# Hybrid decoder block: another order of work and another use of buffers in the first chunk

## The diff under test

In chunk 0 alone:

- The input units run in the order blocks 2, 3, 0, 4, 1, 5, 6, so the first `xr` units come before the `gel` units, and the blocks are loaded in that order. Five PSUM banks are taken in turn instead of two.
- VectorE copies each raw gate out of PSUM (`gcp`); ScalarE applies the eight gelus to the copies in one group later on.
- The running tile of each recurrent unit (`acc`) is in the third x buffer, X[2], with a place for each of the eight, instead of three rotating tiles. Its first tap is a `tensor_scalar` on VectorE, instead of an `Identity` activation on ScalarE. The gate product is also written to X[2]. Chunk 2's x is loaded once this is used.
- Squares of y, of the convolution and of chunk 1's x stand late in the order, and so do the gate products.
- Blocks 0 and 1 (the gate weights) stay in `mring0` and `mring1` for chunk 1. Blocks 7 to 9 go to `mring2`, `fring0` and `fring1`, and MLP blocks 0 and 1 to `fring2` and `fring3`. MLP blocks 2 and 3 are loaded after the last output-projection unit. Chunk 1's x is loaded later.

The third `exp` of a unit gets its own semaphore, `a_e3`, and stands later in chunk 0's order.

```diff
+ORDER = [("gel", j) for j in range(8)] + SEQ20
+POS = {u: n for n, u in enumerate(ORDER)}
+FIRST = ORDER[8:16] + ORDER[0:4] + ORDER[16:20] + ORDER[4:8] + ORDER[20:28]
+FIRST_CASTS = (2, 3, 0, 4, 1, 5, 6)
+NTH = [{u: n for n, u in enumerate(FIRST)}] + [POS] * (NC - 1)
+USED = [1 + max(NTH[0][u] for u in ORDER[4 * b:4 * b + 4]) for b in range(7)]
+TURN = [(0, 1, 5, 6, 7)] + [(0, 1)] * (NC - 1)
...
-        gelu_unit(18.0 + 1.8 * k, 0, k)
+        put(70.0 + 0.7 * k, "gelu", 0, k)
...
-    base = 35.0
+    base = 22.0
...
-            if c == 0 and kind == "xr":
-                now += 5.5
-            elif c == 0 and kind == "wo" and i == 0:
-                now = at["xr", 7] + 36.0
+            if c == 0 and kind == "wo" and i == 0:
+                now = base + 94.0
...
+            elif kind == "xr" and c == 0:
...
+                u = 32.0 + 7.4 * i + 7.6 * (i >= 6)
+                put(u - 3.5, "xrb", c, i)
+                put(u - 1.5, "bd", c, i)
...
+                put(u + 9.2, "exp3", c, i)
+                put(u + 9.0, "st2", c, i)
...
+                put(max(u + 11.1, 77.0 + 1.3 * i), "y", c, i)
+                put(max(u + 12.3, 92.5 + 0.8 * i), "sqR", c, i)
...
+                    for k in range(8):
+                        put(u + 15.5 + 0.9 * k, "sqA", c + 1, k)
...
-                put(45.0 + m, "ldX", 1, m)
-                put(base + 5.0 + m, "ldX", 2, m)
+                put(70.0 + 0.2 * m, "ldX", 1, m)
+                put(base - 24.0 + m, "ldX", 2, m)
...
         def mix_in(n):
-            if n < 3:
-                return mring[n], d_m1[n], 16
-            if n < 7:
-                return fring[n - 3], d_m1[n], 16
-            slot = (n - 7) % NMIX
             if n < 10:
-                return mring[slot], d_m1[n], 16
-            return mring[slot], d_mr[slot], 16 * ((n - 10) // NMIX + 1)
+                return (mring + fring + [mring[2], fring[0], fring[1]])[n], d_m1[n], 16
+            slot = (n - 10) % NMIX
+            if n < 12:
+                return mring[slot], d_m1[n - 10], 16
+            return mring[slot], d_mr[slot], 16 * ((n - 10) // NMIX + (slot == 2))
 
         def mlp_in(n):
-            slot = n % NMLP
+            slot = (n + 2) % NMLP
...
+        def lru_tiles(c, i):
+            if c == 0:
+                return X[2][:, i, :], X[2][:, i, :]
+            return acc_t[(8 * c + i) % NACC][:], gl[:, i, :]
+
+        def win_bank(c, n):
+            return banks[TURN[c][n % len(TURN[c])]]
...
+                        if c == 2:
+                            e.wait_ge(v_ysR, 8)
                         e.dma_start(out=X[c % 3][:, 2 * i:2 * i + 2, :], in_=x_d[c][:, 2 * i:2 * i + 2, :]).then_inc(d_x[c % 3][i], 16)
...
                     elif kind == "gelu":
+                        if c == 0:
+                            e.wait_ge(v_gcp, i + 1)
+                            act(gl[:, i, :], gl[:, i, :], AF.Gelu_apprx_tanh).then_inc(a_gel, 1)
+                            continue
...
+                    elif kind == "gcp":
+                        n = NTH[0]["gel", i]
+                        e.wait_ge(p_win, n + 1)
+                        e.tensor_copy(out=gl[:, i, :], in_=win_bank(0, n)[:]).then_inc(v_gcp, 1)
                     elif kind == "taps":
                         J = 8 * c + i
-                        xh, acc = xh_t[i % NXH], acc_t[J % NACC][:]
-                        e.wait_ge(a_tap, J + 1)
+                        xh, acc = xh_t[i % NXH], lru_tiles(c, i)[0]
+                        if c == 0:
+                            e.wait_ge(a_xh, i + 1)
+                            e.tensor_scalar(out=acc, in0=xh[:, 3:515], scalar1=pv[:, PV_RW + 24 + i:PV_RW + 25 + i],
+                                            scalar2=pv[:, PV_RB + i:PV_RB + i + 1], op0=ALU.mult, op1=ALU.add).then_inc(v_t0, 1)
...
                 def first_mlp(n):
 
-                    if n < NMLP:
-                        e.wait_ge(p_win, 4 * (n + 3) + 4)
-                        e.wait_ge(d_cast[n + 3], 16)
+                    if n < 2:
+                        e.wait_ge(p_win, USED[n + 5])
+                        e.wait_ge(d_cast[n + 5], 16)
+                    elif n < NMLP:
+                        e.wait_ge(p_wo, 8)
+                        e.wait_ge(d_cast[n + 6], 16)
...
-                for n in range(7):
+                for n in FIRST_CASTS:
                     first_mix(n)
```

More of the change, by code:

```diff
@@ L72, in pe_units @@
     assert out.count(W[0]) == 64
+    if c == 0:
+        out = [("gel0", i) if kind == "gel" else (kind, i) for kind, i in FIRST] + out[out.index(("wo", 0)):]
     units, n = [], 0
@@ L116, in program_order @@
             now += COST[kind]
-            if c == 0 and kind == "xr":
-                now += 5.5
-            elif c == 0 and kind == "wo" and i == 0:
-                now = at["xr", 7] + 36.0
+            if c == 0 and kind == "wo" and i == 0:
+                now = base + 94.0
             at[kind, i] = now
         length = now - base
+        if c == 0:
+            for k in range(5):
+                put((42.0, 56.0, 66.0, 84.0, 90.0)[k], "ldM", 0, k)
+            put(100.0, "keepW", 0, 0)
+            put(110.0, "keepW", 0, 1)
+            put(now + 21.0, "keepW", 0, 2)
+            put(now + 29.0, "keepW", 0, 3)
         for (kind, i), end in at.items():
@@ L126, in program_order @@
                 pos = POS[kind, i]
-                if pos % 4 == 3:
+                if c > 0 and pos % 4 == 3:
                     put(end + 0.05, "ldM", c, pos // 4)
-                    if c == 0 and pos // 4 >= 3:
-                        put(end + 14.0, "keepW", 0, pos // 4 - 3)
+            if kind == "gel0":
+                put(end - COST[kind], "gel", 0, i)
+                put(end + 0.2, "gcp", 0, i)
             if kind == "W":
@@ L148, in program_order @@
                 gelu_unit(end, c + 1, i)
+            elif kind == "xr" and c == 0:
+                put(end - 1.0, "pre", c, i)
+                put(end + 0.2, "xh", c, i)
+                put(end + 1.2, "his", c, i)
+                put(end + 1.1, "taps", c, i)
+                u = 32.0 + 7.4 * i + 7.6 * (i >= 6)
+                put(u - 3.5, "xrb", c, i)
+                put(u - 1.5, "bd", c, i)
+                put(u + 0.05, "exp1", c, i)
+                put(u + 0.05, "ln1", c, i)
+                put(u + 1.8, "exp2", c, i)
+                put(u + 3.4, "ln2", c, i)
+                put(u + 4.1, "st1", c, i)
+                put(u + 9.2, "exp3", c, i)
+                put(u + 9.0, "st2", c, i)
+                put(u + 11.0, "hst", c, i)
+                put(max(u + 11.1, 77.0 + 1.3 * i), "y", c, i)
+                put(max(u + 12.3, 92.5 + 0.8 * i), "sqR", c, i)
+                put(max(u + 14.3, 94.5 + 0.8 * i), "ssR", c, i)
+                if i == 7:
+                    put(u + 14.7, "rsR", c, 0)
+                    for j in range(8):
+                        put(u + 16.1 + 0.8 * j, "ysR", c, j)
+                    for k in range(8):
+                        put(u + 15.5 + 0.9 * k, "sqA", c + 1, k)
+                        put(u + 17.5 + 0.9 * k, "ssA", c + 1, k)
+                    put(u + 25.5, "rsA", c + 1, 0)
             elif kind == "xr":
@@ L185, in program_order @@
                 put(end + 2.5, "cy", c, i)
-                put(end + 3.4, "csq", c, i)
+                put(end + 3.4 if c else 88.5 + 0.7 * i, "csq", c, i)
                 if i == 3:
+                    if c == 0:
+                        end = 89.0
                     put(end + 4.8, "ssC", c, 0)
@@ L378, in _ @@
                         for k in range(3):
-                            if c == 0:
-                                e.wait_ge(d_cast[7 + k], 16)
-                            load_mix(10 * c + 7 + k + NMIX)
+                            if c > 0:
+                                load_mix(10 * c + 7 + k + NMIX)
+                        if c == 0:
+                            e.wait_ge(d_cast[7], 16)
+                            load_mix(12)
                     elif kind == "ldW":
@@ L398, in _, with wait_taken_out @@
             def _(e):
-                def wait_taken_out(c, pos):
-                    kind, i = ("gel", pos) if pos < 8 else SEQ20[pos - 8]
-                    if kind == "gel":
+                def wait_taken_out(c, n):
+                    kind, i = (ORDER if c else FIRST)[n]
+                    if kind == "gel" and c == 0:
+                        e.wait_ge(v_gcp, i + 1)
+                    elif kind == "gel":
                         e.wait_ge(a_gel, 8 * c + i + 1)
+                    elif kind == "xr" and c == 0:
+                        e.wait_ge(a_xh, i + 1)
                     elif kind == "xr":
-                        e.wait_ge(a_tap, 8 * c + i + 1)
+                        e.wait_ge(a_tap, 8 * (c - 1) + i + 1)
                     elif kind == "gc":
@@ L455, in _ @@
                         for k in range(8):
```

(45 more changed lines are left out.)

81 lines of the change are left out of this document (44 added, 37 removed).

## What the kernel has to compute

```python
h = rmsnorm(x, norm_mix_g[l])
u = jnp.einsum('bsd,dc->bsc', h, w_in[l])
gate_b, gate_c, v, x_r, g = jnp.split(u, split_pts, axis=-1)
y_conv = gate_b * causal_dwconv(gate_c * v, conv_w[l])
xr = causal_dwconv(x_r, rnn_conv_w[l]) + rnn_conv_b[l]
y_rnn = rg_lru(xr, w_a[l], b_a[l], w_x[l], b_x[l], lru_lambda[l])
y_rnn = y_rnn * jax.nn.gelu(g)
y = jnp.concatenate([rmsnorm(y_conv, g_norm_conv[l]),
                     rmsnorm(y_rnn, g_norm_rnn[l])], axis=-1)
x = x + jnp.einsum('bsc,cd->bsd', y, w_out[l])
h = rmsnorm(x, norm_mlp_g[l])
z = jnp.square(jax.nn.relu(jnp.einsum('bsd,df->bsf', h, w_mlp_in[l])))
x = x + jnp.einsum('bsf,fd->bsd', z, w_mlp_out[l])
...
return rmsnorm(x, final_norm_g)
```

## Baseline

| | |
|---|---|
| time, median of 3 runs | 1729.04 us (1727.93 to 1730.18) |
| the profiled execution | 1729.99 us |
| span of its slowest core (core 4) | 1728.5 us |
| PE (TensorE matmul) busy | 1570.2 us (91%) |
| DVE (VectorE) busy | 1012.1 us (59%) |
| ACT (ScalarE) busy | 882.4 us (51%) |
| POOL (GpSimd) busy | 174.4 us (10%) |
| DMA | 281.63 MB, mean 163 GB/s |
| mean granted TensorE clock of core 4 | 0.978 |

### One profiled run, no edit

How to read it: one execution, slowest core, us unless ns; L and a number is a source line. 1 busy time by engine, 2 the same in 40 slices (tenths; PEclk the granted TensorE clock), 3 DMA queues, 4 the chain that set the end, 5 groups by cost and what they waited for, 6 DMA issues and landing times.

```text
span 1728.5 us, 24686 instructions; the slowest of 8 cores (1720.0 to 1728.5 us)
## 1 busy us (share of the span) xinstructions
PE 1570.2 (91%) x6931; PEld 691.2 (40%) x7072; DVE 1012.1 (59%) x1414; ACT 882.4 (51%) x1509; POOL 174.4 (10%) x354
## 2 busy tenths in 40 slices
PE   4557899899999999899998999999998999989997
PEld 1222344444434444344443444344443444434443
DVE  1466376746766377654767457663766547674444
ACT  3674566436662376625664366623766246632212
POOL 1121022100110011100111001100111001110000
PEclk9788999999999999999999999999999999999998
DMA  9997679966432474434733464333744356331632
GB/s 189 202 212 206 197 169 224 223 207 214 159 127 111 140 227 147 146 133 166 238 113 132 146 187 179 123 122 124 242 147 147 110 178 187 114 138 55 215 126 97
DMA packets 43331, 281.63 MB, mean 163 GB/s; under 512 B 4928, under 2 KB 4928, under 8 KB 13120
## 3 DMA queue, kind: packets, MB, share of 16 engines
q1 hardware_dynamic: 39456, 252.78, 42.8%
q0 software_dynamic: 3744, 27.26, 10.0%
HBM read 263.25 MB, written 44.04 MB: 178 GB/s over the span
## 4 chain that ended last, share of the span: by engine, by line
PE 44%; ACT 17%; DVE 14%; issue 13%; DMA 7%; POOL 4%; ACTq 1%; DVEq 0%; POOLq 0%; SPq 0%; another core or an unknown queue 0%
PE bank L521 14%; PE bank L509 10%; PE bank L488 10%; PE bank L456 7%; ACT s_tr L527 7%; DVE s_acc L664 4%; DMA s_fring<-wf 4%; POOL s_gl L823 3%; DVE s_acc L707 3%; DMA ws<-s_fring 3%; PE bank L417 2%; DVE s_ti L703 2%; ACT s_acc L527 2%; ACT s_rt L527 2%; DVE s_z L756 2%
## 5 line engine op out<-in xcount | busy, mean ns | idle before, releaser
L521 PE MATMUL bank<-s_z,s_fring 128*128 128x512 bf16 x1997 | 478.6, 383 | 42.7 <-DVE s_z L756 32.3
L509 PE MATMUL bank<-s_hTb,s_fring 128*128 128x512 bf16 x2005 | 463.4, 379 | 10.9 <-DVE s_x L762 7.5
L456 PE MATMUL bank<-s_hTa,s_mring 128*128 128x512 bf16 x1639 | 395.7, 384 | 23.9 <-DMA s_mring<-wf 11.1
L521 PEld LDWEIGHTS bank<-s_z,s_fring 128*128 128x128 bf16 x2048 | 200.9, 98 | 297.8 <-issue 72.1
L756 DVE TENSOR_TENSOR s_z<-s_rt 128x512 bf16<-128x512 f32 x256 | 198.1, 783 | 201.0 <-ACT s_rt L527 201.0
L509 PEld LDWEIGHTS bank<-s_hTb,s_fring 128*128 128x128 bf16 x2048 | 198.9, 98 | 250.5 <-issue 14.1
L527 ACT ACTIVATE s_sq<-s_x 128x512 bf16<-128x512 f32 x192 | 119.3, 627 | 344.8 <-DVE s_x L747 207.6
L762 DVE TENSOR_TENSOR s_x<-bank,s_x 128x512 f32<-128x512 f32 x256 | 172.1, 686 | 196.2 <-PE bank L521 189.0
L456 PEld LDWEIGHTS bank<-s_hTa,s_mring 128*128 128x128 bf16 x1664 | 163.0, 99 | 227.7 <-issue 41.5
L527 ACT ACTIVATE s_rt<-bank 128x512 f32<-128x512 f32 x256 | 150.4, 592 | 151.1 <-PE bank L509 120.4
L664 DVE SCALAR_TENSOR_TENSOR s_acc<-s_xh,s_pv,s_acc 128x512 f32<-128x512 f32 x192 | 144.3, 751 | 110.1 <-ACT s_acc L527 61.5
(11 more groups left out here) (58 smaller groups left out, 1054.8 us busy)
## 6 DMA issues: line engine op xcount, KB each, us to landing
s_fring<-ws SPq DMA_DIRECT2D x112, 1024.0 KB, 6.8
s_mring<-ws SPq DMA_DIRECT2D x70, 1024.0 KB, 7.4
s_fring<-wf POOLq DMA_DIRECT2D x20, 1024.0 KB, 18.8
ws<-s_fring SPq DMA_DIRECT2D x20, 1024.0 KB, 15.2
s_x<-x SPq DMA_DIRECT2D x32, 512.0 KB, 13.0
y<-s_x SPq DMA_DIRECT2D x32, 512.0 KB, 5.0
s_mring<-wf POOLq DMA_DIRECT2D x6, 1024.0 KB, 36.8
ws<-s_mring SPq DMA_DIRECT2D x6, 1024.0 KB, 26.8
```

Of the source, the lines that this page charges most:

```text
L456: mm = e.matmul(banks[pos % 2][:], lhsT=wv[:, k, k0:k0 + 128], rhs=hTa[:, k, :], start=(k == 0), stop=(k == 7))
L509: mm = e.matmul(bank[:], lhsT=wv[:, k, f0:f0 + 128], rhs=hTb[:, k, :], start=(k == 0), stop=(k == 7))
L521: mm = e.matmul(bank[:], lhsT=wv[:, f % 4, j * 128:(j + 1) * 128], rhs=zb[:, f, :], start=(f == 0), stop=(f == 7))
```

## Timing with the edit

Run time went down by 0.84%.

The changed kernel is 0.84% faster: its ratio to the kernel before is 0.9916, with a 95% interval of 0.9893 to 0.9938. Three runs took 1712.62, 1714.65 and 1716.13 us, against a median of 1729.04 us before, and the profiled execution's slowest core spans 1714.6 us, against 1728.5 us. A run of 1853.64 us, in which the cores of one die had a lower clock, is left out of the ratio.

A forecast was written before the change was run, and what follows sets the result against it. ScalarE was taken to set chunk 0's pace. The projection 25 us earlier and the removed 7.3 us wait sum to 32 us; less 3 us for DMA, a gain of 29 us: 1700 us, 80% range 1690 to 1717 us.

The forecast's parts named there:

- the output projection at 120 us: Chunk 0: last pair at 100 us plus about 20 us puts the projection's start near 120 us, 25 us earlier.
- the earlier start of the recurrent tiles: Chunk 0's start: first x_r unit uses the first landed block at 25.3 us, first gate pair near 36 us.
- gate blocks kept on chip: Behind chunk 0's projection: gate blocks already on chip remove the 7.3 us wait before 177.1 us.
- the interval per tile: Chunk 0's gate pairs: about 3.5 ScalarE operations, 2.1 us, come off each tile's interval, which falls to about 8.2 us.
- ScalarE sets the pace of the gate pairs: Chunk 0: ScalarE, busy 17.1 of 20 us in one stretch, sets the pace; pairs 10.3 us apart on average.
- TensorE is far from full: Chunk 0: TensorE has room, doing 28 input units and eight gate pairs between 25.3 us and the projection at 145.3 us.
- a gap of 8.2 + 7 us with the gelus: Chunk 0's gate pairs: gelus in one go with their table loads add about 7 us to the 8.2 us intervals.
- the tail behind the last pair: Chunk 0, last pair to projection: 17.9 us before, about 20 us with the late squares.
- the term for caution: DMA before the projection: about 100 us of transfers fit before 120 us with little to spare; 3 us taken off.
- large outcome: Converting loads queue behind write-backs, projection waits until 140 us, later MLP blocks hold chunk 0's quarters: 1740 us; slower 0.05.

## Afterwards

### Why the forecast had the direction right and the gain twice too large

The forecast was 1700 us, a gain of 29 us, with a range of 1690 to 1717 us. The kernel takes 1712.62 to 1716.13 us, 0.84% less than before: the upper end of the range. Moments here are medians over the eight cores, and rows are those of the slowest core. The forecast had the output projection at 120 us; it starts at 132.5 us. Of these 12.5 us some 3 are lost up to the sixth gate pair, and 9 behind it.

**The main cause of the gain is the earlier start of the recurrent tiles.** The forecast had the first gate pair at about 36 us instead of 55 us; it came at 34.7 us. With the old order of the blocks put back and the rest of the change kept, the kernel took 1734.47 us, slower than before (1.0030, 1.0017 to 1.0042), and the projection came 18.7 us later. Blocks in the new order are the whole gain up to the projection, and more than it.

**The second gain, gate blocks kept on chip, was in the forecast at 7.3 us, the wait that the trace before showed.** With only these two loads put back the changed kernel took 1725.42 us, about 10 us more. In the traces it is 4.4 us before chunk 1's first gate unit and 3.6 us before the first MLP unit, 8.0 us together, as the second block landed late as well: the wait before the first block alone understated it a little.

**The step that failed in its mechanism is the interval per tile.** The forecast said that ScalarE sets the pace of the gate pairs and that TensorE is far from full. It took 3.5 operations, 2.1 us, off ScalarE's work for a tile, and therefore off the average interval of 10.3 us. From first to sixth pair the interval was 9.30 us before and is 9.04 us now, where 8.2 us were expected. For the kernel before, the reading fits: each of the second to sixth pairs waited for ScalarE's cast of the tile to bf16 (`s_xrb`), 2.7 to 3.5 us on the slowest core, as here (in brackets, idle time before the row and what ended it):

```profile
74.16 0.38 PE L471 MATMUL bank<-s_xrb,s_bda 128*128 128x512 bf16 x1 [3.19 <-ACT s_xrb L527]
```

In the changed kernel TensorE itself sets the pace. The eight `gel` units, which were all done before the first pair, now stand between the pairs, and other input units come sooner too. From first to sixth pair TensorE has 188 matmuls instead of 93, and is busy for 42.60 of 48.19 us instead of 28.83 of 46.95. Its timeline there:

```profile
44.60 3.61 PE L524 MATMUL bank<-s_hTa,s_mring 128*128 128x512 bf16 x16 [2.39 <-DMA s_mring<-wf]
48.05 0.38 PE L539 MATMUL bank<-s_xrb,s_bda 128*128 128x512 bf16 x1
...
52.57 3.61 PE L524 MATMUL bank<-s_hTa,s_fring 128*128 128x512 bf16 x16 [0.47 <-DMA s_fring<-wf]
56.02 0.38 PE L539 MATMUL bank<-s_xrb,s_bda 128*128 128x512 bf16 x1
...
70.30 7.03 PE L524 MATMUL bank<-s_hTa,s_fring 128*128 128x512 bf16 x24 [2.44 <-DVE s_yc L824]
77.16 0.38 PE L539 MATMUL bank<-s_xrb,s_bda 128*128 128x512 bf16 x1
```

Each pair follows straight on 32 to 40 matmuls of input units, and on none of the eight cores does one of these five pairs wait for ScalarE. TensorE's other 5.59 us are waits for blocks that land (3.15 us) and for VectorE to take a unit out of PSUM (2.44 us); their medians over the cores are 2.8 and 1.7 us. The casts are ready 0.3 to 5.0 us before their pairs (the first row below ends at 43.06 us, its pair starts at 48.05 us), and ScalarE waits for TensorE:

```profile
42.44 0.62 ACT L597 ACTIVATE s_xrb<-s_x 128x512 bf16<-128x512 f32 x1
...
64.55 0.69 ACT L597 ACTIVATE s_tr<-bank,s_nba 128x512 f32<-128x512 f32 x1 [1.29 <-PE bank L540]
...
77.91 0.69 ACT L597 ACTIVATE s_tr<-bank,s_nba 128x512 f32<-128x512 f32 x1 [1.62 <-PE bank L540]
```

So the work taken off ScalarE, 40.05 to 32.82 us busy in this stretch, did not shorten it. The check from the other side is the run in which the first tap of each tile was put back on ScalarE: ScalarE was busy for 36.70 us, VectorE for 34.26 instead of 36.76 us, and a pair came every 9.10 us. Neither of their loads sets this pace. With the old order of the blocks put back, the last of these intervals, in which TensorE has no input matmul left, was 7.5 us, so ScalarE's relief is worth something where TensorE is free. No run moved the input units alone: what another place for them would bring is open.

**The loss is between the sixth pair and the projection: 41.1 us before, 52.3 us now, where the forecast had about 43 us** (a gap of 8.2 + 7 us with the gelus, 8.2 us to the last pair, and 20 us). The gap is 20.9 us and the tail behind the last pair 24.5 us, while the interval between is 6.9 us. These two mis-sized terms are the larger part of the miss. There ScalarE is the full engine, with 18.3 of 20 us busy both from 80 to 100 and from 100 to 120 us, and the deferred gelus and squares were put just there. On the slowest core its work in that stretch grew from 31.18 to 42.40 us. Two parts of the 11.2 us by which the stretch grew are measured:

- 5.1 us are four table loads of ScalarE. The gelus "in one go" were three groups in the program, with an exp and an ln of another tile between them, which made six loads of 1.28 us. With the eight next to each other there were two, the gap to the seventh pair fell from 20.9 to 15.8 us, near the 15.2 us of the forecast, and the kernel took 1710.63 us (0.9892, 0.9875 to 0.9910). The forecast counted one group, by the change's name and not by the plan's times. The page "ScalarE: Activation LUTs" of the Trainium skill, section "What ACT_TABLE_LOAD costs", gives 1283 ns for the load, which the trace repeats, and about 1380 ns of drain with it, 2.66 us for each switch. The trace shows no such drain here: each row of gelus starts 1.29 to 1.30 us after its load starts, and four loads less were worth 5.1 us and not 10.6 us, so the measurement decides.
- 2.1 us are squares in front of the last tile's chain. With that tile's ln and exp ahead of them, and the gelus in one group, the stretch from last pair to projection fell from 24.5 to 22.4 us. The kernel's time, 0.9886 of before, can't be told from that of the gelu group alone, so this part rests on the traces.

The other 4.0 us were not isolated. With both edits the stretch is 45.1 us, and it still holds the eight gelus, 4.3 us on ScalarE, which the kernel before did ahead of the recurrent tiles.

**DMA was the term for caution, and its large outcome did not come.** The forecast took off 3 us and held a slower outcome, 1740 us, possible through loads that queue. The DMA engines are full until the projection in both kernels (share 1.02). TensorE's waits for blocks between the first and the sixth pair, 2.8 us in the median core, are of the size of the 3 us, but no run shows how much of them reaches the kernel's time. The projection waited for squares and scaled tiles and not for a block. The two MLP blocks that are now loaded after the projection were there in time; on the slowest core TensorE waited 3.4 us for a later one, and 2.1 us before. From first MLP unit to the end it is 1532.2 us, against 1531.5 us before.

The balance at the first MLP unit: 18.8 us from the block order and 8.0 us from the kept blocks, less the 17.2 us that it came earlier, leave 9.6 us that the rest of the change costs. The sum assumes that the parts add up.

### What to carry to other kernels

When work is put into another order, count every engine's work in the new stretch, and not only in the old one: here TensorE was the engine with time to spare before, and the one that set the pace after. Whether an engine sets the pace is read from what the waits of the next operation end on, not from its busy share alone. Deferring work has a price that depends on where it lands; count the busy time of the engine in the stretch that receives it, and not only in the one that is relieved. And read a group of operations from the order that the program really issues, since an event of another group between two of them can bring table loads that the plan never counted.

### What was not expected of the hardware

Six activation table loads of 1.28 us each stood in 15.5 us of ScalarE's time (88.39 to 103.92 us), 7.7 us in all, and no more was lost around them than the loads themselves. Where TensorE was left with single matmuls between waits, its granted clock fell to the lower level, 1.2 GHz: 0.50 in the stretch from 100 to 120 us, where it was busy for 4.6 of 20 us, against 1.00 from 40 to 60 us with 17.1 us. The matmuls there take 0.58 us instead of 0.38 us, and the first projection units still begin at that level. In the changed kernel this costs about 1 us at the projection's start, an estimate from its first twelve matmuls, which take 4.0 us, and the next twelve, which take 2.8 us.
